# Merge weights and w_o loaded in pieces between gathers, and the samples' block sum a step behind their scan

## The chip, the cores and the metric

The kernel runs on the eight cores of one Trainium2 chip, each with one prompt sequence and four samples of the batch; the cores exchange nothing. The time is that of the slowest core in microseconds, as the median of several executions. The profile is of one execution, on its slowest core.

## The reference, cut to what matters

One decoder layer on 8 prompts of 2048 tokens (16 meta tokens in front) and on 32 single-token samples with 8192 cached tokens each.

```
h = rms_norm(x) ; q,k,v,b_gate,c_gate,x_conv,g_att,g_conv = split(h @ w_in)
# attention, 8 heads of 64: query t reads keys s < t
z = q.k/8 + bias_h
w = exp(log_sigmoid(z) + sum of log_sigmoid(-z) over the keys between s and t)
o_att = w @ v
y_conv = b_gate * conv3(c_gate * x_conv)
m = sigmoid(g_att) * (o_att @ w_att_out) + sigmoid(g_conv) * (y_conv @ w_conv_out)
x = x + m @ w_o
x = x + swiglu(rms_norm(x)) ; y = rms_norm(x)
```

The samples do the same with keys and values gathered from a paged cache through a page table.

## The kernel before, in words

Each core holds its activations on chip in bf16, in four blocks of 512 tokens (c = 0 to 3). Stages: norm, transposes and the convolution branch (to about 159 us); keys, values and queries of block 0; an attention sweep of 164 steps (to about 960 us); the merge of block 3 interleaved with the first half's gate and up projections; the rest of the feed-forward part, in two halves.

The order of all work is one list, `order`, written by the planner (lines 320 to 590). Each engine's program walks this list and picks its own items, so each engine works strictly in list order, and semaphores tie the engines together.

**An attention step** is two key blocks of 128 for one head and 512 queries. Block c has 8 (2c + 2) steps and one for the meta tokens: steps 0 to 16, 17 to 49, 50 to 98 and 99 to 163. PE computes scores (L946, a step ahead), the sum over later keys by triangle matmuls (L963, L964), carries (L979) and the values (L997); ACT does exponential, softplus and exponential (L1040, L1052, L1067); DVE adds (L1187, L1191). In each step `give` issues some matmuls of `fill`, the dense work that has to be done beside: projections of the next blocks (L847, L853, L856), then the merge of earlier blocks. `rate` is the units left over the slots left, rounded up; a gap takes up a slot. An entry "i" of `fill` is an item that is emitted as it is reached. A group's first matmul waits for its operands and for the bank's earlier group to be drained by DVE; the fill rotates over three banks, which it shares with the attention's value groups.

**The merge** of block c runs over eight column blocks dm: gate groups G and H (8 matmuls each, L886, drained at L1359), a sigmoid for each pair (ACT, L1129), then A and B (4 each, L886, L889), each multiplied by its gate on DVE (L1364, L1371) and added on POOL (L1534). It uses one merge weight, 24 blocks of 128x128 in three buffers. For block 0 the weights come from DRAM as f32 and are cast to bf16 by POOL's DMA (`wm`, L1528; three units of 256 KB on chip each), and SP stores them as bf16 (L1605), from where later blocks load them (L1612). Weights 0 to 2 and w_o (L1518, eight such units) are items of block 2's fill; weight dm + 3 is an item behind B and the add of dm. Groups O (8 matmuls each) multiply by w_o and end the block's merge.

**The samples.** Two passes of two samples each. Pass: 64 key steps, one in each attention step, in which POOL waits for the gathered keys, multiplies them by the query (L1504) and starts the gather two steps ahead (L1449), once DVE has reduced the buffer's last use (L1198, at the place of the next step's item). Then six `soft` items: scale and bias (DVE, L1205); exponential and softplus (ACT, L1121, L1123); scan over a partition's 128 tokens (DVE, L1210) and the totals (L1213), and right behind them `us`, a matmul that sums totals over partitions (PE, L866, drained at L1327); three additions (DVE, L1215 to L1220); an exponential (ACT, L1126); casts into the weights of the values (DVE, L1225, L1226). Then the value groups, each of four matmuls on two gathers (L873). POOL's DMAs (gathers, merge weights, w_o, and later w_gu, w_ao and w_d, L1544 to L1554) share one queue; SP's loads and stores have another.

From the list: the first pass's key steps stand in steps 0 to 63, its soft items in 64 to 69, the second pass's query in 70, its key steps in 71 to 134. The first pass's value groups stand in steps 136 to 156, the second pass's soft items in 158 to 163, and the lead, its first six value gathers, behind the first S3 group (L894, L896) of the merge of block 3.

Of the kernel before, what the change touches and what calls it, by code (L numbers as in the profile page):

```python
# [65 lines left out]
def build_program(cache_rows=NPHYS * 64):  # L66
# [37 lines left out]
    with contextlib.ExitStack() as es:  # L104
# [283 lines left out]
        fill = []  # L388
        part = [0]

        def give(units, gaps):
            while fill:
                e = fill[0]
                if e[0] == "i":
                    emit(*e[1:])
                    fill.pop(0)
                elif e[0] == "gap":
                    fill.pop(0)
                    if gaps:
                        return  # L400
                elif units <= 0:
                    return
                else:
                    key = e[1:]
                    if part[0] == 0:
                        open_group(key)
                    d = DEPTH[key[0]]
                    n = min(units, d - part[0])
                    emit("mm", key, part[0], part[0] + n)
                    units -= n  # L410
                    part[0] += n
                    if part[0] == d:
                        emit("drain", key)
                        fill.pop(0)
                        part[0] = 0
# [13 lines left out]
        def samples_v(pr):  # L429
            return [("lead", pr)] + [("V", pr, q) for q in range(NG)] + [("odT", pr)]  # L430

        dec += [("Kend", 0)] + [("soft", 0, n) for n in range(6)] + [("qb", 1)]
        dec += [("K", 1, ch) for ch in range(NCH)] + [("Kend", 1)] + samples_v(0)
        dec += [("soft", 1, n) for n in range(6)] + samples_v(1)

        def sample_item(it):
            if it[0] == "qb":
                whole("qb", 1)
                emit("K0", 1)
            elif it[0] == "soft":  # L440
                emit(*it)
                if it[2] == 2:
                    whole("us", it[1])
            elif it[0] == "lead":
                for j in range(NV):
                    emit("vg", it[1], j)
            elif it[0] == "V":
                whole(*it)
                for j in (2 * it[2] + NV, 2 * it[2] + NV + 1):
                    if j < NCH:  # L450
                        emit("vg", it[1], j)
            elif it[0] == "odT":
                whole(*it)
            else:
                emit(*it)
# [8 lines left out]
        for s in range(NS):  # L464
            c = steps[s][0]
            if s == starts[c]:
                if c == 0:
                    fill += proj(1)
                elif c == 1:
                    fill += proj(2) + [e for e in proj(3) if e[1] != "q"]  # L470
                elif c == 2:
                    fill += [("g", "q", 3, n) for n in range(4)]
                    fill += [("i", "wm", 0, n) for n in range(3)] + [("i", "wo"), ("gap", 1), ("gap", 1)] + merge(0)
                else:
                    fill += merge(1) + merge(2)
            if dec and dec[0][0] == "K":
                sample_item(dec.pop(0))
            emit("tri", s)
            if closes(s):
                emit("carry", rounds.index(s))  # L480
            elif s >= 1 and closes(s - 1):
                key = ("AV", rounds.index(s - 1))
                open_group(key)
                emit("av", key[1])
                emit("drain", key)
            if s + 1 < NS:
                emit("exp1", s + 1)
            if s >= 1 and closes(s - 1):
                emit("factor", rounds.index(s - 1))
            emit("exp3", s)  # L490
            give(rate(starts[c + 1] - 3 - s), True)
            if c < 2 and s + 2 == starts[c + 1]:
                give(10 ** 6, False)
            if s + 2 < NS:
                emit("z", s + 2)
            if s + 1 < NS:
                emit("ln", s + 1)
            if is_meta(s):
                if part[0]:
                    give(DEPTH[fill[0][1]] - part[0], False)  # L500
                for hq in range(4):
                    whole("MV", c, hq)
            if dec[0][0] != "K":
                sample_item(dec.pop(0))
                if dec[0][0] == "V" and s % 2 == 0:
                    sample_item(dec.pop(0))
# [134 lines left out]
        def done(*key):  # L641
            return dense_done, number["dense_done", key]
# [87 lines left out]

        def wm_landed(n):
            if n < 8:
                return wm_land[n % 3], 16 * (n // 3 + 1)
            return wmb_land[n % 3], 16 * len(range(8 + (n - 8) % 3, n + 1, 3))

        def wm_stores(n):
# [28 lines left out]
        def pe_program(pe):  # L765
            def inputs(key):
# [21 lines left out]
                elif kd == "qb":  # L788
                    pe.wait_ge(*drained("q", 4, 0))
                elif kd == "us":  # L790
                    pe.wait_ge(tot_made, key[1] + 1)
                elif kd == "V":
                    if key[2] == 0:
                        pe.wait_ge(wz_made, key[1] + 1)
                elif kd == "odT":
                    pe.wait_ge(*drained("V", key[1], NG - 1))
                elif kd == "MV":
                    pe.wait_ge(wt_made, meta_step[key[1]] + 1)
                    if key[1] == 0 and key[2] == 0:
                        pe.wait_ge(vTm_land, 16 * 8)  # L800
                elif kd == "G":
                    n = 8 * key[1] + key[2]
                    pe.wait_ge(*wm_landed(n))
                    if key[1] >= 2 and key[2] == 0:
                        pe.wait_ge(hload_land[key[1] % 2], 16)
                elif kd == "A":
                    if key[2] == 0:
                        pe.wait_ge(*drained("MV", key[1], 3))
                elif kd == "B":
                    if key[1] >= 2 and key[2] == 0:  # L810
                        pe.wait_ge(yload_land[key[1] % 2], 16)
                elif kd == "O":
                    if key[2] == 0 and key[3] == 0:
                        pe.wait_ge(m_made, number["madd", (key[1], 7)])
                        if key[1] == 0:
                            pe.wait_ge(wo_land, 16)
                elif kd == "As":
                    pe.wait_ge(wao_land, 16)
                    pe.wait_ge(*drained("odT", 1))
                elif kd == "Os":  # L820
                    pe.wait_ge(ms_made, 1)
                elif kd == "fg":
                    hh, f, cbk = key[1:]
                    w = hh * 11 + f // 2
                    if f % 2 == 0 and cbk == 0:
                        pe.wait_ge(wgu_land[w % 2], 16 * (w // 2 + 1))
                    if f == 0:
                        pe.wait_ge(*drained("turn2", hh, min(4 * cbk + 3, 8)))
                elif kd == "dn":
                    if key[3] == 0 and key[2] in (0, 4, 8):  # L830
                        pe.wait_ge(*drained("fu", key[1], NF - 1, key[2] // 4))
                    if key[1] == 0 and key[2] == 0 and key[3] == 0:
                        pe.wait_ge(wd_land, 16 * NF)
# [330 lines left out]
        def dve_program(dve):  # L1164
# [37 lines left out]
            def soft(pr, part_):  # L1202
# [4 lines left out]
                elif part_ == 2:  # L1207
# [3 lines left out]
                    ins.then_inc(pf_made, 1)  # L1211
                    dve.wait_ge(pf_made, pr + 1)
                    dve.tensor_copy(tot_t[:, 0:8], w2_t[:, :, 127]).then_inc(tot_made, 1)  # L1213
                elif part_ == 3:
                    dve.tensor_tensor(w2_t, w2_t, s2_t, ALU.subtract).then_inc(w2_step, 1)  # L1215
                    dve.wait_ge(w2_step, 3 * pr + 1)
                    dve.tensor_tensor(w2_t, w2_t, z_t, ALU.add).then_inc(w2_step, 1)
                    dve.wait_ge(w2_step, 3 * pr + 2)
# [228 lines left out]
        def pool_program(pool):  # L1447
# [21 lines left out]
            for it in order:  # L1469
# [45 lines left out]
                        pool.wait_ge(*done("V", (j - NV) // NCH, ((j - NV) % NCH) // 2))  # L1515
                    gather(vch[j % NV], v_land[j % NV], cv_in, pr, ch)
                elif kd == "wo":
                    pool.dma_start(out=wo_t, in_=wo_in).then_inc(wo_land, 16)  # L1518
                elif kd == "wm" and it[1] == 0:
                    n = it[2]  # L1520
                    if n == 0:

                        pool.wait_ge(*done("q", 3, 3))
                        pool.wait_ge(hspill_out, 16 * 2)
                    if n >= 3:
                        pool.wait_ge(*done("B", 0, n - 3))
                        pool.wait_ge(*wm_stores(n - 3))
                    pool.dma_start(out=wm_t[n % 3], in_=wm_in[it[2]]).then_inc(wm_land[n % 3], 16)  # L1528
                elif kd == "madd":
                    c, dm = it[1:]  # L1530
                    pool.wait_ge(*drained("B", c, dm))
# [270 lines left out]
```

## Time and profile before

| what | us |
|---|---|
| median of 3 runs (lowest, highest) | 1642.42 (1633.87, 1642.72) |
| the profiled execution | 1637.51 |
| its span on the slowest core, core 6 | 1636.0 |
| spans of the eight cores | 1619.6 to 1636.0 |
| PE busy | 1342.8 (82%) |
| DVE, ACT, POOL busy | 709.0, 727.9, 647.8 |
| POOL's DMA queue | 145.41 MB, 42.9% of the span |

The span goes from the first to the last instruction; the profiled execution's own time is 1.5 us more. Busy shares are means over stages of quite different limits. An instruction's line is that of the kernel; "idle before" is the time in which its engine did nothing, and behind the arrow stands what ended it. The names arena and ps stand for all on-chip buffers and for all PSUM banks.

### The profile page before, as it was taken

To read this page: it belongs to the slowest core of one execution; us is meant where nothing else is said; L and a number is where in the kernel's file an instruction comes from. 1 tells how busy PE (TensorE), PEld (TensorE's weight loads), DVE (VectorE), ACT (ScalarE), POOL (GpSimd) and SP (SyncE) were. 2 spreads that over 40 slices of the span, in tenths; PEclk is the share of its full clock that TensorE was granted. 3 is DMA by queue.
4 is the path that set the end of the run, shared out by engine and by line. 5 is a ranking of instruction groups with operands and counts; after the bars stand their busy time and mean duration, and the time that the engine had idled before them with its cause. 6 is when DMAs were issued, how large, how long until landed. Compare 5 with 4: busy or idle time off the path is not lost.

```text
span 1636.0 us, 22222 instructions; the slowest of 8 cores (1619.6 to 1636.0 us)
## 1 busy us (share of the span) xinstructions
PE 1342.8 (82%) x6852; PEld 528.9 (32%) x6852; DVE 709.0 (43%) x1185; ACT 727.9 (44%) x932; POOL 647.8 (40%) x516
## 2 busy tenths in 40 slices
PE   3989878977477767889787757987766999999998
PEld 2434322322122222223222223433222344444443
DVE  5765465663354545555443365422112254211132
ACT  3411657866387775878665553201001232111111
POOL 1001789984626877777654311223334000000000
PEclk9999999988689897989788988999778899999999
DMA  9622445558647574457799838469999532434121
GB/s 212 135 80 95 158 142 178 166 165 161 166 108 218 188 234 142 149 193 236 160 169 187 169 80 217 98 128 192 168 166 167 119 129 104 99 69 78 27 103 66
DMA packets 71463, 238.06 MB, mean 146 GB/s; under 512 B 8934, under 2 KB 9190, under 8 KB 66998
## 3 DMA queue, kind: packets, MB, share of 16 engines
q0 software_dynamic: 45648, 145.41, 42.9%
q1 hardware_dynamic: 25702, 91.24, 15.9%
q8 instruction: 59, 0.97, 0.2%
q14 instruction: 54, 0.44, 0.1%
HBM read 280.15 MB, written 34.74 MB: 192 GB/s over the span
## 4 chain that ended last, share of the span: by engine, by line
PE 50%; DMA 20%; issue 11%; POOL 9%; ACT 6%; DVE 4%; SPq 1%; DVEq 0%; ACTq 0%; POOLq 0%
PE ps L908 17%; PE ps L913 10%; DMA arena<-cache_v,arena 8%; DMA arena<-cache_k,arena 8%; POOL arena L1504 6%; PE ps L886 5%; PE ps L861 4%; PE ps L963 2%; POOL arena L1449 2%; DMA arena<-x1s 2%; PE ps L847 2%; PE ps L889 1%; ACT arena L1052 1%; PE ps L946 1%; PE ps L853 1%
## 5 line engine op out<-in xcount | busy, mean ns | idle before, releaser
L1504 POOL TENSOR_TENSOR arena<-arena 128x1024 f32<-128x1024 f32 x128 | 302.2, 2361 | 75.5 <-DMA arena<-cache_k,arena 72.0
L908 PE MATMUL ps<-arena 128*128 128x512 bf16 (+1 forms) x1760 | 329.5, 345 | 0.0
L886 PE MATMUL ps<-arena 128*128 128x512 bf16 x768 | 209.1, 420 | 43.4 <-DVE arena L1359 25.6
L1040 ACT ACTIVATE arena<-ps,arena 128x1024 f32<-128x1024 f32 (+1 forms) x160 | 164.4, 1028 | 137.5 <-PE ps L946 70.0
L1198 DVE TENSOR_REDUCE arena<-arena 128x16 f32<-128x1024 f32 x128 | 155.8, 1218 | 155.7 <-POOL arena L1504 155.7
L1152 ACT ACTIVATE arena<-ps 128x512 f32<-128x512 f32 (+1 forms) x110 | 56.4, 513 | 346.8 <-PE ps L908 346.7
L908 PEld LDWEIGHTS ps<-arena 128*128 128x128 bf16 x1760 | 148.6, 99 | 177.9 <-issue 22.2
L1067 ACT ACTIVATE arena<-ps,arena 128x1024 bf16<-128x1024 f32 (+1 forms) x160 | 164.5, 1028 | 65.7 <-PE ps L964 64.5
L1449 POOL DMA_INDIRECT arena<-cache_v,arena x128 | 122.2, 955 | 158.3 <-PE ps L873 121.3
L1392 DVE TENSOR_TENSOR arena<-ps,arena 128x512 bf16<-128x512 f32 (+1 forms) x110 | 62.4, 583 | 253.6 <-PE ps L908 247.7
L913 PE MATMUL ps<-arena 128*128 128x512 bf16 (+1 forms) x748 | 163.2, 379 | 0.0
L1052 ACT ACTIVATE arena<-arena 128x1024 bf16<-128x1024 f32 (+1 forms) x160 | 155.3, 971 | 0.2
L1544 POOL DMA_DIRECT2D arena<-w_gu x22 | 12.9, 585 | 340.9 <-PE ps L908 233.7
L1449 POOL DMA_INDIRECT arena<-cache_k,arena x128 | 125.3, 979 | 32.7 <-issue 14.0
L1024 ACT ACTIVATE arena<-arena 128x1024 bf16<-128x1024 f32 (+2 forms) x51 | 53.8, 1054 | 189.0 <-DVE arena L1401 109.5
L963 PE MATMUL ps<-arena 128*128 128x512 bf16 (+1 forms) x320 | 97.1, 388 | 48.4 <-ACT arena L1052 47.6
L886 PEld LDWEIGHTS ps<-arena 128*128 128x128 bf16 x768 | 73.2, 105 | 167.9 <-issue 113.8
L946 PE MATMUL ps<-arena 64*128 64x512 bf16 (+1 forms) x320 | 92.3, 369 | 19.5 <-ACT arena L1067 14.0
L861 PE MATMUL ps<-arena 128*128 128x512 bf16 (+1 forms) x480 | 94.3, 354 | 8.0 <-DMA arena<-w_conv 8.0
L913 PEld LDWEIGHTS ps<-arena 128*128 128x128 bf16 (+1 forms) x748 | 72.1, 97 | 87.1 <-issue 0.9
L873 PE MATMUL ps<-arena 128*32 128x512 bf16 x256 | 36.0, 417 | 68.7 <-DMA arena<-cache_v,arena 64.9
L1534 POOL TENSOR_TENSOR arena<-arena 128x512 bf16<-128x512 f32 x32 | 40.7, 1271 | 106.6 <-DVE arena L1364 100.2
(138 smaller groups left out, 1411.4 us busy)
## 6 DMA issues: line engine op xcount, KB each, us to landing
arena<-w_gu POOLq DMA_DIRECT2D x22, 1024.0 KB, 8.6
arena<-wmb SPq DMA_DIRECT2D x24, 768.0 KB, 5.8
arena<-x SPq DMA_DIRECT2D x32, 512.0 KB, 8.0
arena<-x1s SPq DMA_DIRECT2D x32, 512.0 KB, 5.9
x1s<-arena SPq DMA_DIRECT2D x16, 512.0 KB, 4.0
y<-arena SPq DMA_DIRECT2D x16, 512.0 KB, 2.9
arena<-w_m POOLq DMA_DIRECT2D x8, 768.0 KB, 9.6
wmb<-arena SPq DMA_DIRECT2D x8, 768.0 KB, 13.6
```

The costliest lines, as they stand in the source:

```text
L861: return pe.matmul(out[:, 0:512 if ci < 4 else NM + ND], w[:, n, nn * 128:(nn + 1) * 128], h_cols(ci, n), start=st, stop=sp_)
L886: return pe.matmul(out, w[:, off + n, :], rhs[:, n, :], start=st, stop=sp_)
L908: return pe.matmul(out[:, 0:nn], w[:, 0 if kd == "fg" else 1, n, (f % 2) * 128:(f % 2) * 128 + 128], h2[:, n, c0:c0 + nn], start=st, stop=sp_)
L913: return pe.matmul(out[0:rows, :], aT[n][:, tl * 128:tl * 128 + rows], wd_h[n // 11][:, n % 11, hf * 512:(hf + 1) * 512], start=st, stop=sp_)
L946: ins = pe.matmul(Z[:, a, t0:512], kT[p0:p0 + 64, hq, kcol:kcol + 128], q[p0:p0 + 64, hq, t0:512], start=True, stop=True)
L963: pe.matmul(Z[:, a, t0:512], ntri_b, sp[:, a, t0:512], start=False, stop=True, skip_group_check=True)
L1040: act.activation(e_t[s % 2][:, :, cols(s):512], pz(s)[:, :, cols(s):512], AF.Exp, bias=sbb[:, h:h + 1]).then_inc(e_made, 1)
L1052: act.activation(sp_t[s % 2][:, :, cols(s):512], e_t[s % 2][:, :, cols(s):512], AF.Ln, bias=1.0).then_inc(sp_made, 1)
L1067: act.activation(w_t[s % 3][:, :, cols(s):512], pz(s)[:, :, cols(s):512], AF.Exp, bias=sbb[:, h:h + 1]).then_inc(wt_made, 1)
L1198: dve.tensor_reduce(z_t[:, :, ch * TK:(ch + 1) * TK].rearrange("p h t -> p t h"), kch[j % 3].rearrange("p (t h d) -> p t h d", t=TK, h=8), ...
L1449: pool.indirect_dma_start(out=buf, out_offset=None, in_=src, in_offset=bass.IndirectOffsetOnAxis(ap=idxa[:, pr, ch:ch + 1], axis=0),).then ...
L1504: pool.tensor_tensor(k3, k3, qb_t.unsqueeze(1).broadcast_to([128, TK, 512]), ALU.mult).then_inc(k_multiplied, 1)
```

## The change

A list `trickle` takes the loads of merge weights 0 to 7, three pieces each, and of w_o, eight pieces. One piece is emitted in each attention step, behind the key step's item and ahead of the triangle matmuls. When a gate group of block 0 opens, all of the list up to the last piece of its weight is emitted at once, and when the first O group of block 0 opens, all up to the last piece of w_o. Weight 0 stands in the fill of block 1 (behind the queries of block 2), and two gaps ahead of the merge are gone. The `us` matmul becomes an item of its own, one step behind the scan; the first subtraction stands with the scan. Semaphore counts follow: a weight has landed at 48 instead of 16, w_o at 128.

```diff
--- before.py
+++ after.py
@@ -388,10 +388,22 @@
         fill = []
         part = [0]
 
+        trickle = []
+
+        def trickle_until(item):
+            while item in trickle:
+                emit(*trickle.pop(0))
+
         def give(units, gaps):
             while fill:
                 e = fill[0]
-                if e[0] == "i":
+                if e[0] == "i" and e[1] == "wm" and e[2] == 0:
+                    trickle.extend(("wm", 0, e[3], j) for j in range(3))
+                    fill.pop(0)
+                elif e[0] == "i" and e[1] == "wo":
+                    trickle.extend(("wo", j) for j in range(8))
+                    fill.pop(0)
+                elif e[0] == "i":
                     emit(*e[1:])
                     fill.pop(0)
                 elif e[0] == "gap":
@@ -403,6 +415,10 @@
                 else:
                     key = e[1:]
                     if part[0] == 0:
+                        if key[:2] == ("G", 0):
+                            trickle_until(("wm", 0, key[2], 2))
+                        elif key[:2] == ("O", 0):
+                            trickle_until(("wo", 7))
                         open_group(key)
                     d = DEPTH[key[0]]
                     n = min(units, d - part[0])
@@ -429,18 +445,19 @@
         def samples_v(pr):
             return [("lead", pr)] + [("V", pr, q) for q in range(NG)] + [("odT", pr)]
 
-        dec += [("Kend", 0)] + [("soft", 0, n) for n in range(6)] + [("qb", 1)]
+        def soft_steps(pr):
+            return [("soft", pr, 0), ("soft", pr, 1), ("soft", pr, 2), ("us", pr)] + [("soft", pr, n) for n in (3, 4, 5)]
+
+        dec += [("Kend", 0)] + soft_steps(0) + [("qb", 1)]
         dec += [("K", 1, ch) for ch in range(NCH)] + [("Kend", 1)] + samples_v(0)
-        dec += [("soft", 1, n) for n in range(6)] + samples_v(1)
+        dec += soft_steps(1) + samples_v(1)
 
         def sample_item(it):
             if it[0] == "qb":
                 whole("qb", 1)
                 emit("K0", 1)
-            elif it[0] == "soft":
-                emit(*it)
-                if it[2] == 2:
-                    whole("us", it[1])
+            elif it[0] == "us":
+                whole(*it)
             elif it[0] == "lead":
                 for j in range(NV):
                     emit("vg", it[1], j)
@@ -467,14 +484,16 @@
                 if c == 0:
                     fill += proj(1)
                 elif c == 1:
-                    fill += proj(2) + [e for e in proj(3) if e[1] != "q"]
+                    fill += proj(2) + [("i", "wm", 0, 0)] + [e for e in proj(3) if e[1] != "q"]
                 elif c == 2:
                     fill += [("g", "q", 3, n) for n in range(4)]
-                    fill += [("i", "wm", 0, n) for n in range(3)] + [("i", "wo"), ("gap", 1), ("gap", 1)] + merge(0)
+                    fill += [("i", "wm", 0, 1), ("i", "wm", 0, 2), ("i", "wo")] + merge(0)
                 else:
                     fill += merge(1) + merge(2)
             if dec and dec[0][0] == "K":
                 sample_item(dec.pop(0))
+            if trickle:
+                emit(*trickle.pop(0))
             emit("tri", s)
             if closes(s):
                 emit("carry", rounds.index(s))
@@ -730,7 +749,7 @@
 
         def wm_landed(n):
             if n < 8:
-                return wm_land[n % 3], 16 * (n // 3 + 1)
+                return wm_land[n % 3], 48 * (n // 3 + 1)
             return wmb_land[n % 3], 16 * len(range(8 + (n - 8) % 3, n + 1, 3))
 
         def wm_stores(n):
@@ -813,7 +832,7 @@
                     if key[2] == 0 and key[3] == 0:
                         pe.wait_ge(m_made, number["madd", (key[1], 7)])
                         if key[1] == 0:
-                            pe.wait_ge(wo_land, 16)
+                            pe.wait_ge(wo_land, 16 * 8)
                 elif kd == "As":
                     pe.wait_ge(wao_land, 16)
                     pe.wait_ge(*drained("odT", 1))
@@ -1211,8 +1230,9 @@
                     ins.then_inc(pf_made, 1)
                     dve.wait_ge(pf_made, pr + 1)
                     dve.tensor_copy(tot_t[:, 0:8], w2_t[:, :, 127]).then_inc(tot_made, 1)
+                    dve.wait_ge(tot_made, pr + 1)
+                    dve.tensor_tensor(w2_t, w2_t, s2_t, ALU.subtract).then_inc(w2_step, 1)
                 elif part_ == 3:
-                    dve.tensor_tensor(w2_t, w2_t, s2_t, ALU.subtract).then_inc(w2_step, 1)
                     dve.wait_ge(w2_step, 3 * pr + 1)
                     dve.tensor_tensor(w2_t, w2_t, z_t, ALU.add).then_inc(w2_step, 1)
                     dve.wait_ge(w2_step, 3 * pr + 2)
@@ -1515,17 +1535,21 @@
                         pool.wait_ge(*done("V", (j - NV) // NCH, ((j - NV) % NCH) // 2))
                     gather(vch[j % NV], v_land[j % NV], cv_in, pr, ch)
                 elif kd == "wo":
-                    pool.dma_start(out=wo_t, in_=wo_in).then_inc(wo_land, 16)
+                    n = it[1]
+                    pool.dma_start(out=wo_t[:, n, :], in_=wo_in[:, n, :]).then_inc(wo_land, 16)
                 elif kd == "wm" and it[1] == 0:
-                    n = it[2]
-                    if n == 0:
-
+                    n, j = it[2:]
+                    if j == 0 and n == 0:
+
+                        pool.wait_ge(*done("q", 2, 3))
+                        pool.wait_ge(hspill_out, 16 * 2)
+                    elif j == 0 and n < 3:
                         pool.wait_ge(*done("q", 3, 3))
-                        pool.wait_ge(hspill_out, 16 * 2)
-                    if n >= 3:
+                    elif j == 0:
                         pool.wait_ge(*done("B", 0, n - 3))
                         pool.wait_ge(*wm_stores(n - 3))
-                    pool.dma_start(out=wm_t[n % 3], in_=wm_in[it[2]]).then_inc(wm_land[n % 3], 16)
+                    pool.dma_start(out=wm_t[n % 3][:, 8 * j:8 * j + 8, :],
+                                   in_=wm_in[n, :, 8 * j:8 * j + 8, :]).then_inc(wm_land[n % 3], 16)
                 elif kd == "madd":
                     c, dm = it[1:]
                     pool.wait_ge(*drained("B", c, dm))
```

## Rows read from the trace of the kernel before

**Rows 1.** The page's part 4: the chain that ended last, its shares by line.

```profile
PE ps L908 17%; PE ps L913 10%; DMA arena<-cache_v,arena 8%; DMA arena<-cache_k,arena 8%; POOL arena L1504 6%; PE ps L886 5%; PE ps L861 4%; PE ps L963 2%; POOL arena L1449 2%; DMA arena<-x1s 2%; PE ps L847 2%; PE ps L889 1%; ACT arena L1052 1%; PE ps L946 1%; PE ps L853 1%
```

**Rows 2.** The chain in order of time: start us, duration us, what.

```profile
385.95 35.69 DMA arena<-cache_k,arena
...
446.06 6.45 DMA arena<-cache_k,arena
...
978.56 14.90 DMA arena<-x1s
```

**Rows 3.** The timeline of POOL: start, duration, instruction; idle time before it.

```profile
377.68 2.36 POOL L1504 TENSOR_TENSOR arena<-arena 128x1024 f32<-128x1024 f32 x1
...
380.20 0.97 POOL L1449 DMA_INDIRECT arena<-cache_k,arena  x1 [0.16 <-issue]
...
381.17 1.71 POOL L1528 DMA_DIRECT2D arena<-w_m  x3
...
382.79 0.62 POOL L1518 DMA_DIRECT2D arena<-w_o  x1
...
421.77 2.34 POOL L1504 TENSOR_TENSOR arena<-arena 128x1024 f32<-128x1024 f32 x1 [31.20 <-DMA arena<-cache_k,arena]
...
442.93 0.57 POOL L1528 DMA_DIRECT2D arena<-w_m  x1
...
452.65 2.37 POOL L1504 TENSOR_TENSOR arena<-arena 128x1024 f32<-128x1024 f32 x1 [1.36 <-DMA arena<-cache_k,arena]
...
475.56 1.27 POOL L1534 TENSOR_TENSOR arena<-arena 128x512 bf16<-128x512 f32 x1 [20.55 <-DVE arena L1364]
...
527.07 2.36 POOL L1504 TENSOR_TENSOR arena<-arena 128x1024 f32<-128x1024 f32 x1 [5.30 <-DMA arena<-cache_k,arena]
```

**Rows 4.** The timeline of PE, same columns.

```profile
299.03 1.04 PE L853 MATMUL ps<-arena 128*128 128x512 bf16 x4
...
379.19 0.60 PE L963 MATMUL ps<-arena 128*128 128x512 bf16 x2
...
392.15 3.57 PE L886 MATMUL ps<-arena 128*128 128x512 bf16 x8 [7.56 <-DMA arena<-w_m]
...
408.47 0.59 PE L963 MATMUL ps<-arena 128*128 128x512 bf16 x2 [0.17 <-ACT arena L1052]
...
426.28 1.87 PE L886 MATMUL ps<-arena 128*128 128x512 bf16 x4 [16.45 <-DVE arena L1359]
...
436.80 1.01 PE L963 MATMUL ps<-arena 128*128 128x512 bf16 x2 [3.84 <-ACT arena L1052]
...
449.69 0.38 PE L963 MATMUL ps<-arena 128*128 128x256 bf16 x2
...
450.45 1.69 PE L886 MATMUL ps<-arena 128*128 128x512 bf16 x7
...
471.16 0.57 PE L866 MATMUL ps<-arena 128*128 128x8 f32 x2 [6.25 <-DVE arena L1213]
...
953.29 0.36 PE L866 MATMUL ps<-arena 128*128 128x8 f32 x2 [1.83 <-DVE arena L1213]
```

**Rows 5.** DMA at 281-345, 380-425, 1123-1290 us: packets, MB, share; issues, KB, landing.

```profile
q0 software_dynamic: 2448, 8.91, 45.4%
...
arena<-cache_k,arena POOLq DMA_INDIRECT x17, 4.6
...
q0 software_dynamic: 1097, 6.33, 76.6%
...
q0 software_dynamic: 10656, 25.69, 95.8%
...
arena<-w_d POOLq DMA_DIRECT2D x22, 256.0 KB, 13.3
```

**Rows 6.** The timeline of ACT.

```profile
467.42 1.28 ACT L1052 ACT_TABLE_LOAD   x1
...
468.72 1.06 ACT L1052 ACTIVATE arena<-arena 128x1024 bf16<-128x1024 f32 x1
```

## The prediction

> **What bounds the kernel now.** I read four views, in this order. The page's chain of work shares says that matmuls end about half of the span, but gathers of the sample cache and POOL's multiply on the gathered keys end some 22% (8.0, 7.7 and 5.8%) [rows 1]: in the attention sweep three lines run side by side (PE, the key chain gather-multiply-reduce over queue, POOL and DVE, and ACT), and whichever is last in a step holds all, as DVE works in one written order. The chain in order of time shows where it goes wrong: one key gather of 35.69 us at 386 us, against 6.45 us for one that stands behind a single merge weight [rows 2]. POOL's timeline names the cause. In attention step 53 POOL issues three merge weights and w_o in one go (381.17 to 383.4), then waits 31.20 us for a gather queued behind them [rows 3]. PE's timeline gives the damage: a wait of 7.56 us for the first weight, then 16.45 us for a PSUM drain that DVE cannot do because its key reduce stands ahead of it, and matmuls at half pace behind it (0.5 us each at 436.80) [rows 4]. Step 54 starts at 379.19 and step 63 at 449.69: 70.5 us for nine steps [rows 4].
>
> **Part 1, the burst at step 53.** The burst goes. What it is worth is what is late next, so I walk through steps 54 to 63 with the new order. The rate of fill is 288 units over 41 slots now (two gaps fewer): 8 units at step 50 and 7 from 51 on, so query projection ends in step 54 and gate group (0,0) starts there. One piece a step from 55: weight 1 at 55 and 56, but group (0,1) opens in step 56 and flushes its third piece. POOL reaches a step's multiply about 2 us after PE starts the step (step 53's multiply at 377.68; PE starts step 54 at 379.19, some 3.7 us after 53), so its two pieces of step 56 go out 5.5 to 6.5 us into the step, and PE asks for them at 3 us. A key gather alone lands in 4.6 us (median) and costs the queue 45.4% of 64 us over 17, 1.7 us [rows 5]. Two pieces and a gather in front land some 7 us after issue, so PE waits 9 us: what its 7.56 us wait was. Until step 59 PE is then where it was before, 408.47 [rows 4]. From there a step takes 3.7 us, or 4.1 on POOL (2.36 multiply, 0.97 gather, two gaps of 0.1, and a piece's issue of 0.6, as w_o's 0.62 [rows 3]). Four steps are 16 us, and a sigmoid with two table loads (1.28 each [rows 6]) adds 4: step 63 starts near 429 instead of 449.7. **Gain 20 us**, of which the next items are paid. Bounds: 30 (all stall gone, nine steps at 3.7 plus the sigmoid) and 10 (queue work of a gather and a piece, 3.4 us, stretching each of the eight steps by 1.3).
>
> In the sweep before, weight 0's three pieces go out at steps 34 to 36, behind the query group that ends in step 33 (four units at 299.03 [rows 4]). POOL is back to back there, so 3 x 0.6 = **loss 2 us** (0 to 3; 2 us are inside the slack that a meta step leaves, hence 0 at best).
>
> **Part 2, the flush at step 63.** The pieces form one list, first in, first out, and a group flushes all up to its own last piece. Weights 3 to 7 join the list as their predecessors are consumed, behind w_o's eight pieces. The rates from step 59 on equal the old ones (224 units over 33 slots, 7 a step), so group (0,3) opens in step 63, as before, 1.7 us into it (step at 449.69, seven fill matmuls from 450.45, of which four belong to another group [rows 4]). By then the list has given w_o's pieces 0 to 3 (steps 60 to 63). Opening (0,3) issues four of w_o and three of weight 3 at once, and PE waits for the very last of them. Before, weight 3 left at 442.93, well ahead [rows 3]. A piece's price on the queue: the burst window holds 6.33 MB at 76.6% of 45 us = 34.5 us; four gathers of 0.52 MB at 1.7 us take 6.8 us and 2.1 MB, leaving 27.7 us for 4.2 MB, 1.7 us for a piece of 0.26 MB [rows 5]. Eight pieces (the step's own included) are 13.6 us, and 2.9 us (4.6 less 1.7) stand between last byte and semaphore: 16.5 us from first issue. First issue is when step 63's multiply ends: at 452.65 + 2.37 before, 5.3 us into the step [rows 3], but POOL is hardly behind in the new order, so 0 to 5 us into it. PE waits 15 to 20 us less what POOL runs ahead; I take 15, and 2 us for the matmuls behind it, which run at half pace after such a wait (0.45 us each at 392.15 against 0.24 at 450.45 [rows 4]). There are no key gathers in flight and nothing to hide it: **loss 17 us** (8 to 24).
>
> Weights 5 and 7 are late by the same rule, a piece at a time. Weight 5's second piece stands behind POOL's add that waits for DVE (as at 475.56 [rows 3]) two steps ahead of its use: 3 us. Weight 7's last piece leaves a step before group (0,7) opens, with POOL lagging: some 5 us for PE, against the gather wait that the single load caused (5.30 us at 527.07 [rows 3]), net 1. **Loss 4 us** (0 to 10). The 23 more issues on POOL (32 pieces in place of nine loads) are in these sums. The waits that come with them stand ahead of pieces only (query group of sweep 2 done, store of the weight three before, its B group done), all met by then; what queues behind them on POOL is the next key multiply. SP's stores wait for a count of 48 in place of 16 and keep their place.
>
> **Part 3, the block sum.** PE waits 6.25 us for the scan at 471.16 and 1.83 at 953.29 [rows 4]. The first does not all go: ACT delivers step 67's softplus only at 468.72 + 1.06 [rows 6], so PE could go on at 469.9 instead of 471.6. **Gain 2 us** there (0 to 5; the subtraction, now ahead of that step's drain on DVE, is the reason for 0) and 2 at the second. The two items more push the last two steps of the second softmax behind the attention, which takes an exponential of some 1 us off ACT before the last meta step: 3 us in all at the tail (1 to 5). The rest of the list moves one and two steps; every key step and value group is still there, so their sum stays.
>
> **Part 4, the start of the merge of sweep 3.** There the chain waits 14.90 us for an x1s tile [rows 2] that shares the queues' engines with two gate/up loads and six value gathers. Those six now leave after the third small group, some 25 us later: 6 x 1.7 = 10 us less traffic ahead; half of it counts, less one table load of 1.28 on ACT. **Gain 4 us** (-2 to 9).
>
> **Sum.** 20 - 2 - 17 + 2 - 4 + 3 + 4 = 6 us. The profiled execution took 1637.5 us (span 1636.0), so 1631.5; it lies 4.9 us under the median of the three runs, from which the same sum gives 1636.4. I take 1633.
>
> **The rivals.**
> *A. The flush is cheap.* If w_o's pieces land within their steps and POOL is ahead of PE at step 63, PE waits 5 us there and the steps before run at 3.7: 28 - 2 - 5 + 2 - 2 + 3 + 4 = 28 us, about 1612. For it: POOL has nothing but a 2.36 us multiply in steps 62 and 63. Against: eight pieces are 13.6 us of queue whatever POOL does.
> *B. The stall only moves.* The flush costs the full 24, weights 5 and 7 the full 10 and part 4 gives nothing: 20 - 2 - 24 + 2 - 10 + 3 = -11, 1649. For it: PE waits directly on the flush, while before it ran five steps through the burst.
> *C. Pieces cost more than their bytes.* If each piece held the queue 2 us longer than its bytes take, a step with a gather and a piece would have 1.7 + 1.7 + 2 = 5.4 us of queue work in place of 4.1 on POOL: ten steps 13 us, the flush 8 x 2 = 16, weights 5 and 7 another 4; 6 - 33 = 27 us slower, 1664. It decides from 0.75 us a piece, where 8 x 0.75 in the flush eats the 6 us. Against it: part 4 of the kernel moves 25.69 MB in 95.8% of 167 us, 1.63 us for 0.26 MB, though 22 of its loads are single 256 KB ones [rows 5]; the bulk loads of the burst came to 1.7. The Trainium skill, "DMA: Bandwidth & Descriptors", section "Anatomy of one DMA", puts a fixed cost of about 2 us on every DMA, and its "Bandwidth" section advises batches of 1 MiB and more; by that alone 23 more DMAs would cost up to 46 us. By the trace that fixed part is latency, which overlaps, and not queue time.
>
> **How the numbers follow.** Forecast 0.62, A 0.20, B 0.12, C 0.06. A measurement of this kernel tells about 1% from no change, 16 us. Faster by over 1% of the median (under 1626): all of A and a tenth of the forecast, 0.27. Slower by over 1% (above 1659): C and a little of B, 0.07. Same 0.66. The likeliest case alone spans 1620 to 1645; the range reaches to A and B and leaves C out: 1611 to 1650.
>
> **What would show it.** Right: no POOL wait over 10 us near 386; a PE wait for the first half of weight 1 of 5 to 10 us near 390; step 63 near 430; behind it one PE wait of 12 to 20 us for w_m with seven loads issued in a row on POOL; the block sum without a wait of PE; six value gathers about 25 us later after attention's end. Wrong: no PE wait for w_m over 5 us (then A), key gathers of 8 us beside single pieces (then C), or step 63 later than 440.

## The result, and the profile after

The changed kernel is slower: median 1654.62 us against 1643.22 us, ratio 1.0073 (95% interval 1.0048 to 1.0097), some 12 us. The medians here and below take in every execution, while the ratios leave out those that fell in a slower state of the chip, which every kernel has at times, so a gain or loss is read from the ratio. The forecast was 6 us faster (1633, range 1611 to 1650), so it was wrong in sign and the time fell outside the range.

The page of the profile after shows what is new: a merge weight stands in the chain, where there was none [rows 1], and the line of the gate groups (L905 now, L886 before) waits for one 40.3 us in all.

```profile
PE ps L927 17%; PE ps L932 10%; DMA arena<-cache_v,arena 8%; PE ps L905 6%; DMA arena<-cache_k,arena 5%; POOL arena L1524 5%; PE ps L880 4%; POOL arena L1469 3%; PE ps L982 2%; DMA arena<-w_m 2%; ACT arena L1071 2%; PE ps L866 1%; PE ps L965 1%; PE ps L908 1%; DMA arena<-x1s 1%
L905 PE MATMUL ps<-arena 128*128 128x512 bf16 x768 | 211.5, 424 | 57.6 <-DMA arena<-w_m 40.3
```

The chain in order of time has the merge weights three times, and no key gather over 10 us near 386 us any more; the wait for the x1s tile is what it was [rows 2].

```profile
397.10 6.67 DMA arena<-w_m
...
442.71 14.05 DMA arena<-w_m
...
531.34 9.72 DMA arena<-w_m
...
997.76 14.84 DMA arena<-x1s
```

PE's timeline after, against [rows 4] (its lines: L982 starts a step, L905 is a gate group, L885 the block sum). Step 54 starts at 383.35 and step 63 at 434.95.

```profile
383.35 0.60 PE L982 MATMUL ps<-arena 128*128 128x512 bf16 x2
...
403.91 1.01 PE L905 MATMUL ps<-arena 128*128 128x512 bf16 x2 [10.64 <-DMA arena<-w_m]
...
434.95 0.38 PE L982 MATMUL ps<-arena 128*128 128x256 bf16 x2
...
435.72 1.04 PE L905 MATMUL ps<-arena 128*128 128x512 bf16 x4
456.90 1.44 PE L905 MATMUL ps<-arena 128*128 128x512 bf16 x3 [20.15 <-DMA arena<-w_m]
...
482.27 0.39 PE L885 MATMUL ps<-arena 128*128 128x8 f32 x2
...
541.19 2.72 PE L905 MATMUL ps<-arena 128*128 128x512 bf16 x6 [9.52 <-DMA arena<-w_m]
```

The stall at weight 0 and the drain stall behind the burst are gone, and three waits for pieces stand in their place, of 10.64, 20.15 and 9.52 us (steps 56, 63 and 78). POOL's timeline shows their sources, against [rows 3]: two pieces behind one gather for step 56; step 63's own piece of w_o with four flushed ones (x5) and three of weight 3 (x6, with weight 4's three of the next steps); weight 7's pieces one a step, the last at 531.34.

```profile
396.53 1.19 POOL L1551 DMA_DIRECT2D arena<-w_m  x2
...
436.71 2.37 POOL L1524 TENSOR_TENSOR arena<-arena 128x1024 f32<-128x1024 f32 x1
439.01 2.70 POOL L1539 DMA_DIRECT2D arena<-w_o  x5
441.67 3.20 POOL L1551 DMA_DIRECT2D arena<-w_m  x6
...
521.50 0.62 POOL L1551 DMA_DIRECT2D arena<-w_m  x1
...
527.17 0.61 POOL L1551 DMA_DIRECT2D arena<-w_m  x1
...
531.34 0.63 POOL L1551 DMA_DIRECT2D arena<-w_m  x1
```

**Where the time goes, by step.** The first matmul of each attention step can be read from PE's timeline on every core. The table takes the start of a step in the profiled executions, as mean over the six cores that have all 164 (two lack a few records), and gives the difference to before. The last row is the mean of the spans of these six cores. The first rows show how far one profile can be trusted: up to step 17 all kernels do the same, and they differ by up to 1.8 us from before and 2.7 us from one another.

| step | before, us | changed | E1 | E2 | E3 | E4 | E5 | E6 | E7 | E8 |
|---|---|---|---|---|---|---|---|---|---|---|
| 17 | 231.2 | +0.3 | -0.2 | +0.8 | +0.7 | +0.5 | +1.5 | +1.8 | -0.9 | +0.7 |
| 34 | 297.6 | +0.1 | +0.2 | +0.4 | +1.2 | +0.9 | +1.7 | +1.9 | -0.8 | +0.7 |
| 50 | 360.4 | +3.8 | -0.2 | +4.0 | +4.8 | +5.9 | +5.0 | +1.9 | -0.7 | +1.9 |
| 54 | 376.1 | +3.4 | -0.1 | +3.4 | +4.7 | +5.5 | +4.6 | +1.7 | -0.7 | +1.1 |
| 59 | 401.9 | +8.1 | +0.5 | +8.8 | +9.6 | +4.9 | +9.8 | +3.0 | -0.4 | +1.1 |
| 63 | 443.4 | -13.2 | +1.3 | -12.4 | -11.6 | -14.7 | -11.4 | +4.2 | -13.4 | -18.2 |
| 64 | 446.7 | +6.0 | +1.4 | +7.2 | -10.5 | -11.6 | -2.6 | +4.5 | -12.8 | -15.8 |
| 67 | 465.5 | +5.3 | -0.2 | +8.2 | -11.9 | -12.8 | -3.5 | +4.6 | -12.8 | -16.8 |
| 71 | 484.2 | +7.1 | +1.7 | +13.2 | -10.0 | -11.0 | -1.4 | +4.9 | -12.8 | -15.1 |
| 78 | 516.0 | +6.3 | +1.1 | +14.0 | -9.9 | -11.9 | -1.7 | +4.4 | -13.3 | -16.0 |
| 80 | 523.1 | +18.7 | +1.1 | +27.0 | -9.9 | -11.2 | +11.7 | +4.4 | -13.3 | -16.0 |
| 99 | 614.3 | +11.7 | -0.4 | +21.0 | -11.3 | -11.8 | +5.8 | +3.4 | -12.8 | -15.9 |
| 163 | 955.2 | +15.0 | +0.4 | +20.0 | -8.1 | -9.9 | +7.1 | +5.9 | -10.5 | -16.2 |
| end | 1625.6 | +16.7 | -0.1 | +22.2 | -7.2 | -11.8 | +6.6 | +9.5 | -8.8 | -17.1 |

The changed kernel loses 3.7 us between steps 34 and 50, gains 16.6 between 54 and 63 (4.7 lost up to 59, 21.3 gained behind it), loses 19.2 in step 63 alone, and 12.4 from 78 to 80, of which 7.0 come back by 99. From step 99 on it loses 5 more, but E6, whose time is not to be told from before, shows 6 there in its one profile: that part is not resolved.

### The profile page after: what moved, and what is told of

Same layout as the page of the kernel before. It is cut to its first block, busy times and chain, and to the rows that moved or that the text cites. A ratio compares the mean times of both kernels' runs of the same rounds, so it can differ in the third digit from the quotient of the medians.

```text
span 1657.3 us, 22251 instructions; the slowest of 8 cores (1633.5 to 1657.3 us)
## 1 busy us (share of the span) xinstructions
PE 1346.0 (81%) x6852; PEld 528.0 (32%) x6852; DVE 709.5 (43%) x1185; ACT 731.1 (44%) x934; POOL 661.5 (40%) x539
## 4 chain that ended last, share of the span: by engine, by line
PE 48%; DMA 19%; issue 13%; POOL 9%; ACT 6%; DVE 4%; SPq 1%; DVEq 0%; ACTq 0%; POOLq 0%
PE ps L927 17%; PE ps L932 10%; DMA arena<-cache_v,arena 8%; PE ps L905 6%; DMA arena<-cache_k,arena 5%; POOL arena L1524 5%; PE ps L880 4%; POOL arena L1469 3%; PE ps L982 2%; DMA arena<-w_m 2%; ACT arena L1071 2%; PE ps L866 1%; PE ps L965 1%; PE ps L908 1%; DMA arena<-x1s 1%
## 5 line engine op out<-in xcount | busy, mean ns | idle before, releaser
L905 PE MATMUL ps<-arena 128*128 128x512 bf16 x768 | 211.5, 424 | 57.6 <-DMA arena<-w_m 40.3
L982 PE MATMUL ps<-arena 128*128 128x512 bf16 (+1 forms) x320 | 97.2, 388 | 51.2 <-ACT arena L1071 50.3
L905 PEld LDWEIGHTS ps<-arena 128*128 128x128 bf16 x768 | 73.6, 106 | 184.7 <-issue 132.0
L965 PE MATMUL ps<-arena 64*128 64x512 bf16 (+1 forms) x320 | 93.3, 373 | 17.4 <-ACT arena L1086 11.7
## 6 DMA issues: line engine op xcount, KB each, us to landing
arena<-x SPq DMA_DIRECT2D x32, 512.0 KB, 11.2
```

The lines of the kernel that those rows point to most:

```text
L905: return pe.matmul(out, w[:, off + n, :], rhs[:, n, :], start=st, stop=sp_)
L965: ins = pe.matmul(Z[:, a, t0:512], kT[p0:p0 + 64, hq, kcol:kcol + 128], q[p0:p0 + 64, hq, t0:512], start=True, stop=True)
L982: pe.matmul(Z[:, a, t0:512], ntri_b, sp[:, a, t0:512], start=False, stop=True, skip_group_check=True)
```

## The experiments

The theory: the loss is made of late pieces, above all the flush of w_o ahead of weight 3 at step 63. Rivals: the pieces themselves (issues on POOL, cost on the queue), the shift of the sample work, and a stall that merely moves. E1 to E4 are compared with one set of executions of the kernel before, E5 to E8 with another.

**E1, the block sum alone.** The kernel before with these edits:

```diff
+        def soft_steps(pr):
+            return [("soft", pr, 0), ("soft", pr, 1), ("soft", pr, 2), ("us", pr)] + [("soft", pr, n) for n in (3, 4, 5)]
...
-                if it[2] == 2:
-                    whole("us", it[1])
+            elif it[0] == "us":
+                whole(*it)
...
+                    dve.wait_ge(tot_made, pr + 1)
+                    dve.tensor_tensor(w2_t, w2_t, s2_t, ALU.subtract).then_inc(w2_step, 1)
```

> The kernel before with the block sum one step behind the scan and nothing else (loads whole, at their old places). Theory (the flush at step 63 and late weights carry the loss): this part is worth 0 to -3 us, steps 64 to 67 shorter by 1 to 2 us, nothing elsewhere; ratio 0.998 to 1.001. Rival (the two items more push the sample work behind the attention and cost there): +4 to +10 us, seen behind step 136 or in the merge of block 3.

Measured: 1637.1 us, ratio 0.9988 (0.9974 to 1.0002). Steps 64 to 67 are 1.6 us shorter, and step 71 is 1.9 later again. PE's wait for the scan is gone, but the step that it held waits for ACT, which was the next in line:

```profile
468.51 1.01 PE L964 MATMUL ps<-arena 128*128 128x512 bf16 x2 [5.00 <-ACT arena L1053]
```

The rival falls: from step 99 to the end nothing is lost. By itself this part is worth 2 us by the ratio, with an interval that reaches to no change.

**E2, the changed kernel without it.** The same edits taken back.

> The changed kernel with the block sum back in the scan's step. Theory: still slower than before by 10 to 15 us (ratio 1.006 to 1.010), with the PE waits for w_m near 392, 436 and 531 us all there. Rival (the shift of the samples carries the loss): no slower than before.

Measured: 1656.89 us, ratio 1.0121 (1.0100 to 1.0143). The loss is there, so the shift of the samples does not carry it. It is even larger than expected (1.006 to 1.010), and the table says where: steps 64 to 71 cost 5 us more than in the changed kernel. The wait for the scan is back there (1.7 us of it by step 67), and weight 5 is now late, a wait which the changed kernel with its extra step has not. The line is from core 6; on the slowest core this wait is 3.99 us:

```profile
491.14 1.44 PE L904 MATMUL ps<-arena 128*128 128x512 bf16 x3 [4.61 <-DMA arena<-w_m]
```

**E3, weights 3 to 7 whole.** The changed kernel; a weight from 3 on is emitted whole where its item stands, so it neither queues behind w_o nor flushes it:

```diff
+                if e[0] == "i" and e[1] == "wm" and e[2] == 0 and e[3] >= 3:
+                    emit("wm", 0, e[3], 0)
+                    fill.pop(0)
```

> The changed kernel with merge weights 3 to 7 loaded whole, at once where their item stands in the fill (as before the change); weights 0 to 2 and w_o stay in pieces. Theory: the flush of w_o ahead of weight 3 is gone, the 20 us wait at step 63 and the 10 us wait at step 79 vanish; 22 to 28 us less than the changed kernel, 8 to 14 us less than before (ratio to before 0.991 to 0.996). Rival (the pieces themselves, each with its issue on POOL and its share of the queue, slow the steps): at most 8 us less than the changed kernel, no better than before.

Measured: 1631.7 us, ratio 0.9938 (0.9916 to 0.9959). Against the changed kernel's 1.0073 that is 1.35%, 22 us, at the lower end of what the theory expected and far from the rival's 8. Step 63 loses 1.1 us where the changed kernel lost 19.2, and steps 78 and 79 lose nothing (the "wait at step 79" of the expectations stands at the end of step 78). Of PE's waits for a weight two are left, that of step 56 and a short one at step 63:

```profile
398.26 1.01 PE L909 MATMUL ps<-arena 128*128 128x512 bf16 x2 [9.96 <-DMA arena<-w_m]
...
432.18 0.81 PE L909 MATMUL ps<-arena 128*128 128x512 bf16 x3 [0.98 <-DMA arena<-w_m]
```

**E4, all weights whole.** As E3 with the bound at 0: only w_o is in pieces.

> As the run before, with weights 0 to 2 whole too: weight 0 behind block 2's queries, weights 1 and 2 behind block 3's, only w_o in pieces. Theory: weight 1 leaves two steps earlier, so the 10 us wait at step 56 shrinks to under 4 us, while one gather behind two weights is late by up to 6 us; 3 to 8 us less than the run with weights 3 to 7 whole, ratio to before 0.986 to 0.993. Rival (a whole weight in the queue stalls the gathers as much as the wait it avoids): equal to the run before within 2 us.

Measured: 1626.32 us, ratio 0.9932 (0.9906 to 0.9958). The wait at step 56 fell only to 6.68 us, where under 4 was expected, and the table has step 59 at +4.9 in place of +9.6. In the time no gain over E3 shows: the ratios are 0.0006 apart, 1 us, where 3 to 8 us were expected, and the intervals overlap almost wholly. The rival, no difference within 2 us, is not excluded.

```profile
401.57 1.01 PE L909 MATMUL ps<-arena 128*128 128x512 bf16 x2 [6.68 <-DMA arena<-w_m]
```

**E5, weights ahead of w_o.** The changed kernel, all in pieces, with the list reordered:

```diff
-                    trickle.extend(("wm", 0, e[3], j) for j in range(3))
+                    at = next((i for i, t in enumerate(trickle) if t[0] == "wo"), len(trickle))
+                    trickle[at:at] = [("wm", 0, e[3], j) for j in range(3)]
```

> The changed kernel with one edit: a merge weight's three pieces go into the list ahead of w_o's pieces that still wait there. All loads stay in pieces, one a step, with the same flush rule. Theory (w_o ahead of weight 3 in the flush is what costs at step 63): weight 3's pieces leave in steps 61 to 63, the wait at step 63 falls from 20 us to 5 to 9 us, the waits at steps 56 and 79 stay; 10 to 15 us less than the changed kernel, ratio to before 0.997 to 1.002. Rival (single pieces one a step are too slow whatever their order): under 5 us less than the changed kernel, ratio 1.004 or more.

Measured: 1646.47 us, ratio 1.0020 (0.9998 to 1.0042), by the ratios 9 us less than the changed kernel: at the edge of the ratio that was expected, a little short of the 10 us. This is the cleanest test of the flush: the same pieces, the same rule, another order. The wait at step 63 falls to 7.79 us, that at step 56 stays, and that for weight 7 is longer, where it was expected to stay. In the table step 63 loses 8.8 us in place of 19.2, against 1.1 in E3, so some 10 us of that loss are w_o's place in the list and most of the rest are weight 3's own pieces, one a step and therefore late:

```profile
405.89 1.01 PE L906 MATMUL ps<-arena 128*128 128x512 bf16 x2 [10.99 <-DMA arena<-w_m]
...
446.52 1.44 PE L906 MATMUL ps<-arena 128*128 128x512 bf16 x3 [7.79 <-DMA arena<-w_m]
...
534.55 2.72 PE L906 MATMUL ps<-arena 128*128 128x512 bf16 x6 [14.22 <-DMA arena<-w_m]
```

**E6, the old burst in pieces.** The kernel before; each of its loads is cut into pieces and issued back to back at the old place:

```diff
-                    pool.dma_start(out=wo_t, in_=wo_in).then_inc(wo_land, 16)
+                    for n in range(8):
+                        pool.dma_start(out=wo_t[:, n, :], in_=wo_in[:, n, :]).then_inc(wo_land, 16)
```

> The kernel before with the same loads at the same places, each weight issued as three pieces and w_o as eight, back to back. Theory (a piece costs the queue its bytes only): the burst lands as before, within 2 us of the 36 us gather; ratio 0.998 to 1.003, POOL issuing 13 times 0.6 us more in the burst, under the wait. Rival (about 2 us a DMA on the queue): the burst is 26 us longer, 10 us or more slower, ratio 1.01 or more.

Measured: 1645.07 us, ratio 1.0008 (0.9977 to 1.0038). POOL spends 9.2 us on the 17 issues in place of 2.3, and the gather behind them still ends at 421.9 us, where it ended at 421.6 before [rows 2]:

```profile
381.06 4.87 POOL arena L1530 x9
392.69 29.22 DMA arena<-cache_k,arena
...
385.80 4.35 POOL L1519 DMA_DIRECT2D arena<-w_o  x8
```

The first two lines are from the chain, the last from POOL's timeline. A piece costs the queue its bytes and nothing else that shows here. That excludes rival C.

**E7, w_o alone in pieces.** The kernel before; w_o's eight pieces one a step from step 54, each weight whole at its old place:

```diff
+                if e[0] == "i" and e[1] == "wo":
+                    trickle.extend(("wo", j) for j in range(8))
+                    fill.pop(0)
...
+            if trickle:
+                emit(*trickle.pop(0))
             emit("tri", s)
```

> The kernel before with w_o alone in eight pieces, one a step from step 54 on; all merge weights whole where they were, the two gaps and the block sum as before. Theory: the burst falls from 17 units to 9, the gather behind it from 36 us to about 17 and POOL's wait from 31 to about 12; the 7.6 us wait for weight 0 stays, sweep 1 costs nothing; 10 to 16 us less than before, ratio 0.990 to 0.994. Rival (weight 0 must be early for any gain): within 4 us of before.

Measured: 1630.23 us, ratio 0.9938 (0.9915 to 0.9961): some 10 us less than before, from one load alone. The rival, that weight 0 must be early for any gain, falls. POOL's longest wait for a gather fell from 31.20 [rows 3] to 17.5 us, where about 12 was expected (in the rows of waits the numbers are the sum, the count and the longest), and sweep 1 costs nothing (step 50 at -0.7):

```profile
POOL arena L1512 <- DMA arena<-cache_k,arena: 42.7, 14, 17.5
PE ps L894 <- DMA arena<-w_m: 8.3, 2, 6.7
```

This is the ratio of E3, in which weights 0 to 2 are in pieces and weight 0 is early as well. So what the change gains can be had from w_o alone, and no run shows that the early weight 0 adds to it.

**E8, weight 0 at the end of sweep 1.** As E4, with one item moved:

```diff
-                    fill += proj(2) + [("i", "wm", 0, 0)] + [e for e in proj(3) if e[1] != "q"]
+                    fill += proj(2) + [e for e in proj(3) if e[1] != "q"] + [("i", "wm", 0, 0)]
```

> The run with weights 0 to 7 whole, with weight 0 moved from step 33 to the end of block 1's fill (step 48). Theory: the 5 us that sweep 1 loses between steps 34 and 50 when weight 0 is loaded there come from POOL and the gathers being back to back in steps 34 to 48; at its end, where POOL waits some 3 us anyway, they cost 0 to 2; 3 to 5 us less than that run, ratio to before 0.989 to 0.992. Rival (the load costs the same wherever gathers run): equal to that run within 1 us.

Measured: 1624.91 us, ratio 0.9910 (0.9877 to 0.9942), the lowest ratio here, 15 us under the kernel before. From step 34 to 50 it loses 1.2 us, where E4 lost 5.0: what the load costs goes with its place, against the rival. That POOL has time free at the new place is the reason expected, not one that this run isolates. The profile shows the difference; the two ratios (0.9910 and 0.9932) don't separate, and neither do their intervals from that of E7.

## Why the prediction was wrong

Its walk through the list held in structure: weight 1's flush in step 56, the flush of four pieces of w_o and three of weight 3 in step 63, the single wait behind it, a block sum without a wait of PE. What failed were the sizes of its terms, nearly all to the same side, in a sum of gains and losses that nearly cancel. The largest misses are the two that had least under them: 5 us for the block sum and its tail, and 4 us for the merge of block 3, of which the runs show 0 to 2 us together. Point by point, with the terms of the forecast:

- **The burst (gain 20).** It measured 16.6 us from step 54 to 63. The step's wait for weight 1 was 10.64 us, not 9, and cost 4.7 us against before, not 0. Behind it the gain came as worked out.
- **Weight 0 in sweep 1 (loss 2).** 3.7 us, steps 34 to 50; POOL has no slack there, as the forecast said, and the pieces' issues are 1.8 us of it. The rest was not tried separately; E8 shows that it goes with the place.
- **The flush (loss 17).** 19.2 us. The queue's price was right: in 439 to 457 us it was busy 94.9% of 18 us for 2.59 MB, 1.7 us for a piece. But POOL finished its multiply 4.1 us into the step (434.95 to 439.08), where I had let it run ahead.

```profile
q0 software_dynamic: 1419, 2.59, 94.9%
```

- **Weights 5 and 7 (loss 4, net 1 of it for weight 7).** The total, 5.7 us from step 64 to 99, was near, but its parts were not, so this was partly luck. Weight 5 cost PE nothing where 3 us were forecast; without the item added for the block sum it costs 4.61 us (E2). Weight 7 cost 9.52 us of wait and 12.4 us of steps, of which 7.0 came back, for a reason that no run shows: 4.6 us net from step 71 to 99 in place of 1. Its last piece was issued 0.3 us before PE came to need it and landed after 9.72 us; the 5 us forecast would have been a landing in some 5. I had priced only POOL's own queue. In the first view below (527 to 542 us) SP's queue has 35% of the same engines for loads and stores of the merge. POOL's timeline shows that the queue was also behind: the gather issued at 526.16, ahead of that piece, held up the multiply until 535.66. In the second view (431 to 437 us) SP's queue moves nothing, and two pieces land in 4.7 us. No run separates the other queue from the backlog.

```profile
q0 software_dynamic: 843, 2.32, 58.4%
q1 hardware_dynamic: 464, 1.93, 35.4%
...
526.16 1.01 POOL L1469 DMA_INDIRECT arena<-cache_k,arena  x1 [0.17 <-issue]
...
535.66 2.33 POOL L1524 TENSOR_TENSOR arena<-arena 128x1024 f32<-128x1024 f32 x1 [3.69 <-DMA arena<-cache_k,arena]
...
q0 software_dynamic: 288, 0.79, 54.1%
arena<-w_o POOLq DMA_DIRECT2D x2, 256.0 KB, 4.7
```

- **The block sum (gain 2 and 3).** E1: 1.6 us by step 67, given back by step 71. That ACT is next in line was seen; that steps 68 to 71 would take the gain back was not, and which of the shifted items does it was not tried.
- **The merge of block 3 (gain 4).** The x1s tile took 14.84 us with the six value gathers later and 14.90 us with them beside it [rows 2], so what the tile waits for is not these gathers; what it is was not tried. From step 163 to the end the six kernels with the shifted block sum take 670.3 us in the mean of their profiles (668.5 to 672.2), the four without it 672.3 (670.4 to 674.1): some 2 us may be there for the tail and the merge together, where 7 were forecast.

In place of 20 - 2 - 17 + 2 - 4 + 3 + 4 the table has 16.6 - 3.7 - 19.2 - 5.7 (steps 64 to 99) and nothing that can be told for the rest, 12 us slower. Of the 18 us between this and the forecast, 9 are the gains of the block sum, the tail and the merge of block 3 that did not come, 3.4 are missing from the burst's gain, and 5.6 are losses that were larger. That the timing says 12 us too is no proof of each term, as the profiles alone have 5 us more behind step 99. The time missed by 4 us more, because 1633 starts from about 1639, where the median of 20 executions before is 1643.22.

Of the rivals B, the stall that only moves, came nearest (11 us slower, 1649), though not by its own sum. Its chance of 0.12 was too low: E5 shows that w_o's place in the list alone was worth 9 us, and E3 that weights 3 to 7 in pieces cost 22 us, more than all that the vanished burst gave. Of rival C one sign did show, a key gather of over 8 us beside single pieces (issued at 526.16, waited for until 535.66), but E6 finds no added queue time in the pieces themselves.

The Trainium skill ("DMA: Bandwidth & Descriptors", section "Anatomy of one DMA") puts some 2 us on each DMA, most of it a completion receipt, so latency and not queue time. These runs agree: taken as queue time it would have made E6 26 us longer in the burst, and E6 is unchanged, while a lone key gather costs 1.7 us of queue and lands in 4.6 [rows 5].

## What to carry to other kernels

In this kernel a load cut into pieces was ready only when its last piece had landed. So spreading a load that nobody waits for soon is a gain (w_o, E7), and spreading one with a near deadline moves a wait from the queue to the engine that needs it (weights 3 to 7, E3). In one first-in, first-out list an urgent item pays for all that is queued ahead of it: sort by due time, and look in the planner for every place where a deadline flushes the list. When a forecast is a small difference of two large terms, its range should be that of the terms.

## What the runs showed of the hardware that I had not expected

Seventeen DMAs in place of four moved the end of the same 36 us burst by 0.3 us, though POOL took 6.9 us longer to issue them (E6). And the time in which a 256 KB piece lands was not fixed by its size: 9.72 us with SP's queue at 35% of the engines and an earlier gather still under way, against 4.7 us for such pieces with SP's queue still, in the same profile.
